# First attention: a shorter step on TensorE, and the absolute value of the scores taken on ScalarE

### What is the reference?

```python
def stick_breaking_attention(q, k, v):
    ...
        z = jnp.einsum('bhqd,bhkd->bhqk', q_blk, k_blk,
                       preferred_element_type=jnp.float32) * inv_sqrt_d
        ...
        mask = s_idx < t_idx
        log1m = jnp.where(mask, -jax.nn.softplus(z), 0.0)
        excl = lax.cumsum(log1m, axis=3, reverse=True) - log1m
        a = jnp.where(mask, jnp.exp(jax.nn.log_sigmoid(z) + excl), 0.0)
        outs.append(jnp.einsum('bhqk,bhkd->bhqd', a, v_blk.astype(jnp.float32)))
    return jnp.concatenate(outs, axis=2).astype(q.dtype)
```

### What was edited?

The loop on TensorE has 10 steps in place of 11, those on ScalarE and VectorE 11 in place of 12. In step i TensorE now does the scores of pair i, the values of pair i-2 and last the sums of pair i-1. ScalarE writes |z| from PSUM into tile 0 and takes exp with a scale of -1; VectorE no longer computes 2 max(z, 0) from z, and its max waits for ScalarE's absolute value. The probabilities are those of pair i-1, the output copy and its low part those of pair i-3.

```diff
--- before.py
+++ after.py
@@ -759,16 +759,16 @@
             pe.wait_ge(maskr_ready, 2)
             pe.wait_ge(proj_taken, 16)
             pe.wait_ge(v_taken, 4)
-            for i in range(PAIRED + 3):
-                if 2 <= i < PAIRED + 2:
-                    args(i - 2)
+            for i in range(PAIRED + 2):
                 if i < PAIRED:
                     if i >= 3:
 
                         pe.wait_ge(prob_ready, i - 2)
                     scores(i)
-                if i >= 3:
-                    weighted(i - 3)
+                if i >= 2:
+                    weighted(i - 2)
+                if 1 <= i <= PAIRED:
+                    args(i - 1)
 
             def project(m):
 
@@ -1134,21 +1134,26 @@
                     ahead(n, f)
 
 
-            for i in range(PAIRED + 4):
+            for i in range(PAIRED + 3):
                 if i < PAIRED:
                     e = att[:, i % 2, 0, :, :]
+                    act.wait_ge(z_done, i + 1)
+                    if i >= 2:
+
+                        act.wait_ge(lp_ready, i - 1)
+                    fn(e, ps[:, 2 * (i % 3):2 * (i % 3) + 2, 0:384], ACT.Abs).then_inc(absz_ready, 1)
                     act.wait_ge(absz_ready, i + 1)
-                    order(fn(e, e, ACT.Exp))
+                    order(fn(e, e, ACT.Exp, scale=-1.0))
                     fn(e, e, ACT.Ln, bias=1.0).then_inc(log_ready, 1)
-                if 2 <= i < PAIRED + 2:
-                    m = i - 2
+                if 1 <= i <= PAIRED:
+                    m = i - 1
                     act.wait_ge(arg_done, m + 1)
                     if m >= 2:
 
                         act.wait_ge(o_done, m - 1)
                     fn(att[:, m % 2, 2, :, :], ps[:, 2 * (m % 3):2 * (m % 3) + 2, 0:384], ACT.Exp).then_inc(prob_ready, 1)
-                if i >= 4:
-                    m = i - 4
+                if i >= 3:
+                    m = i - 3
                     act.wait_ge(o_done, m + 1)
                     fn(mixT_hi[:, m, :], wk(2 + m % 2)[:, 0:T], ACT.Copy).then_inc(oT_hi, 1)
             for n in (N_WO, N_WO + 1):
@@ -1426,21 +1431,20 @@
                 for s in range(TT):
                     ve.tensor_copy(v[:, s, i * COLS:(i + 1) * COLS], acc[:, s, i * COLS:(i + 1) * COLS]).then_inc(v_taken, 1)
 
-            for i in range(PAIRED + 4):
+            for i in range(PAIRED + 3):
                 if 1 <= i <= PAIRED:
                     t = att[:, (i - 1) % 2, 1, :, :]
                     dve.wait_ge(log_ready, i)
                     ve.tensor_tensor(t, t, att[:, (i - 1) % 2, 0, :, :], ALU.add).then_inc(lp_ready, 1)
                 if i < PAIRED:
                     z, t = ps[:, 2 * (i % 3):2 * (i % 3) + 2, 0:384], att[:, i % 2, 1, :, :]
-                    dve.wait_ge(z_done, i + 1)
+                    dve.wait_ge(absz_ready, i + 1)
                     if i >= 2:
 
                         dve.wait_ge(arg_done, i - 1)
                     order(ve.tensor_scalar(t, z, 0.0, None, ALU.max))
-                    ve.scalar_tensor_tensor(att[:, i % 2, 0, :, :], t, -2.0, z, ALU.mult, ALU.add).then_inc(absz_ready, 1)
-                if i >= 4:
-                    m = i - 4
+                if i >= 3:
+                    m = i - 3
                     dve.wait_ge(oT_hi, m + 1)
                     ve.tensor_tensor(mixT_lo[:, m, :], wk(2 + m % 2)[:, 0:T], mixT_hi[:, m, :].bitcast(F32), ALU.subtract)\
                       .then_inc(oT_ready, 1)
```

### What did one profiled run look like?

The page is one execution under the profiler, slowest core; times in us unless marked ns, Lnnn a source line. Parts: engine busy times, 40 slices in busy tenths (PEclk is TensorE's granted clock), DMA queues, the critical chain, the costliest instruction groups (busy, mean ns, idle before and its releaser), DMA issues.

```text
span 1197.5 us, 14902 instructions
## 1 busy us (share of the span) xinstructions
PE 971.9 (81%) x5929; PEld 702.8 (59%) x5929; DVE 487.5 (41%) x745; ACT 374.5 (31%) x632; POOL 1.9 (0%) x7
## 2 busy tenths in 40 slices
PE   5799999699678999999689887977677767776763
PEld 4799899599456898998579764423131313131311
DVE  3656656644545566566556754220101010101010
ACT  3545545554343555455454531000000000000000
POOL 0000000000000000000000000000000000000000
PEclk9899999899998999999899998988887888788877
DMA  9554555455104355555240685999999999999994
GB/s 359 183 209 170 185 206 162 136 167 203 53 1 157 142 182 180 199 183 183 91 175 1 239 331 208 416 421 421 421 421 421 421 422 421 422 421 422 421 422 169
DMA packets 93159, 310.29 MB, mean 259 GB/s; under 512 B 2496, under 2 KB 3520, under 8 KB 92992
## 3 DMA queue, kind: packets, MB, share of 16 engines
q1 hardware_dynamic: 92688, 308.17, 66.1%
q0 software_dynamic: 432, 1.57, 0.4%
HBM read 308.68 MB, written 1.05 MB: 259 GB/s over the span
## 4 chain that ended last, share of the span: by engine, by line
PE 58%; DMA 16%; DVE 12%; SPq 6%; ACT 5%; issue 3%; DVEq 0%; ACTq 0%
PE ps L594 13%; DMA ring<-in_w_exp_down 13%; PE ps L595 13%; PE ps L596 13%; PE ps L968 6%; SPq L555 6%; PE ps L951 4%; DMA ring<-in_w_exp_up 2%; PE ps L988 2%; PE ps L980 2%; DVE w_lo L1368 2%; DVE hT_lo L1341 1%; ACT h L1018 1%; PE ps L613 1%; ACT w_hi L1076 1%
## 5 line engine op out<-in xcount | busy, mean ns | idle before, releaser
L1354 DVE TENSOR_TENSOR w_lo<-ring,w_hi 128x1024 fp32r<-128x1024 f32 x162 | 195.3, 1224 | 114.1 <-ACT w_hi L1061 114.1
L594 PE MATMUL ps<-hT_hi,w_hi 128*128 128x256 f32 x736 | 212.5, 289 | 10.2 <-DVE hT_lo L1341 7.9
L595 PE MATMUL ps<-hT_lo,w_hi 128*128 128x256 f32 x736 | 210.2, 286 | 0.0
L596 PE MATMUL ps<-hT_hi,w_lo 128*128 128x256 f32 x736 | 210.1, 286 | 0.0
L1061 ACT ACTIVATE w_hi<-ring 128x1024 fp32r<-128x1024 f32 x162 | 168.9, 1053 | 73.2 <-PE ps L596 67.5
L968 PE MATMUL ps<-ring,x 128*32 128x512 f32 x992 | 139.7, 712 | 58.7 <-DMA ring<-in_w_exp_up 49.7
L594 PEld LDWEIGHTS ps<-hT_hi,w_hi 128*128 128x128 f32 x736 | 143.2, 195 | 13.4 <-issue 11.0
L595 PEld LDWEIGHTS ps<-hT_lo,w_hi 128*128 128x128 f32 x736 | 143.3, 195 | 0.8 <-issue 0.2
L596 PEld LDWEIGHTS ps<-hT_hi,w_lo 128*128 128x128 f32 x736 | 143.2, 195 | 0.0
L980 PE MATMUL ps<-ring,moe 128*32 128x512 f32 x512 | 83.4, 788 | 53.8 <-DMA ring<-in_w_exp_down 51.1
L968 PEld LDWEIGHTS ps<-ring,x 128*32 128x32 f32 x992 | 34.7, 124 | 156.4 <-issue 78.5
(11 more groups left out here) (241 smaller groups left out, 1050.9 us busy)
## 6 DMA issues: line engine op xcount, KB each, us to landing
ring<-in_w_exp_down SPq DMA_DIRECT2D x32, 2048.0 KB, 23.0
ring<-in_w_exp_gate SPq DMA_DIRECT2D x31, 2048.0 KB, 22.8
ring<-in_w_exp_up SPq DMA_DIRECT2D x31, 2048.0 KB, 23.0
ring<-in_w_up SPq DMA_DIRECT2D x16, 2048.0 KB, 7.8
ring<-in_w_down SPq DMA_DIRECT2D x16, 2048.0 KB, 7.8
ring<-in_w_in SPq DMA_DIRECT2D x6, 2048.0 KB, 8.6
ring<-in_w_kv SPq DMA_DIRECT2D x4, 2048.0 KB, 9.4
ring<-in_w_q SPq DMA_DIRECT2D x2, 2048.0 KB, 9.8
```

Of the source, the lines that this page charges most:

```text
L594: mm(out, a_hi, b_hi, start=start, stop=False, skip_group_check=True)
L595: mm(out, a_hi, b_lo, start=False, stop=False, skip_group_check=True)
L596: return mm(out, a_lo, b_hi, start=False, stop=stop, skip_group_check=True)
L1354: ve.tensor_tensor(w_lo[:, f, :].rearrange("p (k w) -> p k w", k=KD), src, w_hi[:, f, :].rearrange("p (k w) -> p k w", k=KD).bitcast(F32), ...
```

### How fast was the old version?

| what | before |
| --- | --- |
| time, median of 3 | 1203.42 us |
| profiled execution: time, span | 1199.25 us, 1197.5 us |
| first attention, first scores to first product with w_o | 306.13 to 357.16 us of the span |
| TensorE busy between 306 and 357 us, granted clock | 35.58 us, 0.93 |
| VectorE busy, ScalarE busy between 306 and 357 us | 25.02 us, 21.10 us |
| DMA share between 306 and 357 us, and between 357 and 420 us | 0.00, 0.40 |
| VectorE, each of max, difference and softplus sum of a pair | 0.95 us |
| ScalarE, exp and ln of a pair | 0.84 us each |
| ScalarE, probabilities of a pair, from PSUM | 0.80 us |
| ScalarE, output copy of a pair; VectorE, its low part | 0.38 us; 0.42 us |
| idle time of ScalarE before exp, waiting for the difference | 31.9 us in 8 waits |

### Faster or slower?

About level: a run takes 0.48% less time than it did.

The changed kernel takes 1196.74 us (median of 11 runs) against 1203.37 us (median of 11 runs of the kernel before, taken beside it). The ratio is 0.9952, with a 95% interval of 0.9938 to 0.9965: about 5.8 us faster by the ratio and 6.6 us by the medians, where 10.6 us were forecast. The profiled execution took 1195.11 us, with a span of 1193.3 us.

A forecast was written before the change was run, and what follows sets the result against it. No engine was taken as full; a chain of waits bounds each attention step. First sums 7.2 us, two steps of 4.1, five of 4.5 and 2.5 make 40.4 against 51.0, giving 1192.8 us, range 1190.6 to 1196.

The forecast's parts named there:

- one chain close a step of the old attention: Old attention: scores, max, difference, exp, ln, probabilities and again scores set the step of 5.85 us, with no engine full.
- Probabilities, output copy, low part, softplus sum, sums, next probabilities, 4.5 us: Changed attention: this new loop closes a step, at the 4.5 us read from the old kernel's end (350.16 to 354.67).
- The attention, forecast at 40.4 us: Whole attention up to the product with w_o: 40.4 us, against 51.0 before, so 10.6 us less.
- first sums done: Start of the changed attention: the first sums are done about 7.2 us after the stage starts.
- two steps: Early in the changed attention, before output copies begin: two steps of 4.1 us, TensorE's time for scores, values and sums.
- 2.5 us at the end: End of the changed attention: 2.5 us to the product with w_o.
- everything behind it moves forward by as much: Stages behind the attention: all start earlier by the attention's full 10.6 us.
- No load and no other engine held the later stages back: Behind the attention: the next weights are already there, and expert loads start when ring slots are freed.

### Why was the prediction right about the attention and wrong about the total?

The direction was right, the size was not: 10.6 us less was forecast (1192.8 us, range 1190.6 to 1196), and the kernel takes 1196.74 us, 5.8 us less by the ratio 0.9952 and 6.6 us less by the medians. A clock of 0.5 below is half of TensorE's full clock, 1.2 GHz in place of 2.4; the experts are the last stage, whose weights are streamed.

- **The cause of the gain was read rightly, the old step only in part.** The prediction had one chain close a step of the old attention: scores, max, difference, exp, ln, probabilities and the next scores. The trace of the kernel before shows it in its first full steps, where VectorE's max waited 1.15 us for the scores (5.84 us a step). In the later ones (5.90 us) max came straight behind the softplus sum, and the step closed without TensorE: softplus sum, max, difference, exp, ln, probabilities, output copy and the low part of the output. No engine was full in either. Taking the absolute value on ScalarE removes the difference and takes max out of both. This edit alone gave a step of 4.71 us and a kernel of 1197.3 us, nearly all of the change's effect. The new order of steps alone kept the step at 5.90 us and gave 1203.7 us, no faster. The main cause of the measured gain is therefore the shorter chain of a step. The prediction treated both edits as one and did not see that the order adds little: with it the step went from 4.71 to about 4.6 us.
- **The new step was sized rightly.** "Probabilities, output copy, low part, softplus sum, sums, next probabilities, 4.5 us" measured 4.6 to 4.7 us. The attention, forecast at 40.4 us, took 40.69 us in the profiled execution, and the forecast's other terms came out too: first sums done after 7.1 us (7.2 forecast), two steps of 4.02 us (4.1) and 2.5 us at the end.
- **The step that failed was "everything behind it moves forward by as much".** No load and no other engine held the later stages back, as it said, but TensorE ran them at a lower granted clock. The stage from the attention's end to the experts grew from 387.53 to 394.55 us with unchanged code, as the time at a clock of 0.5 in it went from 30.7 to 47.8 us. With TensorE's idle time filled by matmuls of zeros in both kernels, that stage took 384.20 us in both, at a clock of 1.00, and the experts started 10.41 us earlier. That places this loss with the clock. Over all executions the mean granted clock of the whole kernel points the same way: 0.918 before, 0.911 changed, and with the idle time filled 0.929 and 0.934. The clock of 0.93 in the attention was at hand when the forecast was made, and it took every later stage as fixed in length.
- **A second part of the loss is in the attention.** Two of four profiled executions of the changed attention (two with idle time filled behind it, two without) had 6.8 us at a clock of 0.5 near its start and took 43.5 us, not 40.7: the first sums over a softplus tile took 2.93 us in place of 1.56, and ScalarE's third absolute value came 2.8 us later. The attention of before took 51.0 us in three traces with 6.8 us at 0.5, and 51.9 us in one with 13.7 us, 6.8 of them in that same place. There TensorE stands idle before its scores anyway (8.2 us in five waits for the probabilities), and the slow clock cost 0.9 us in place of 2.8. The shorter chain hid less of it.
- **The end of the kernel is not what took most of it.** Behind the experts stands a loop over further expert passes, all of them skipped with these inputs. With it removed from both kernels, they still lie only 6.5 us apart (1196.85 and 1190.37 us).

The Trainium skill, page "TensorE: Matmul & The Clock Gate", section "Part 1: The HAM clock gate", says that the halved clock is the state without activity, that activity lifts it, and that one kernel can see different numbers of slow matmuls from run to run. The traces agree: filling TensorE's idle time took the stretches at 0.5 behind the attention from 30.7 and 47.8 us to 3.4 us, and of the four executions of the changed attention, whose code is the same up to there, two have none of them and two have 6.8 us.

What stays open: why the stretches add up to more behind a shorter attention. The three largest idle gaps of TensorE from the attention to the second block are the same in the kernel before and the changed one (2.62, 3.16 and 9.9 us), yet the three traces without fillers and with a short attention have 41 to 48 us at 0.5 and the three with a long one 31 to 34 us. Six single executions do not settle whether that is the denser work ahead or the moments at which the gaps fall. With the idle time filled in both kernels, the medians (8.1 us apart with the loop over further passes, 7.5 without) also stay below the 10.4 us of the trace, while the best runs lie 10.1 and 10.5 us apart; without fillers the best runs lie 3.5 and 3.1 us apart. Only one execution of each kernel is profiled, so how the median ones lose the difference is not shown.

The 7.0 us that the stage behind the attention lost are also more than the 4 us by which the medians miss the forecast: the profiled execution of the kernel before, at 1199.25 us, was 4 us faster than its median. The nearest trace to a median one is that of the new order alone, whose step is as long (5.90 us) and which took 1203.73 us, with 52.33 us for the attention and 390.44 us behind it. Against the changed kernel without the loop, which has its slow clock in the same place early in the attention (43.53 and 392.54 us), 8.8 us are gained in the attention and 2.1 us lost behind it. As an estimate from these two, the 4 us are missing about half in the attention and half behind it; no trace of a median execution of the kernel before shows it.

### What carries over to other kernels?

Look for the ring that closes a software pipeline: the sequence of operations, each queued behind the other on its engine or waiting for its result, that comes back to where it began. There can be two of nearly the same length, as here (5.84 and 5.90 us), and an edit has to shorten both. Time a new ring with rows where its sequence already stands. Here a new order of steps brought nothing while the ring was whole. Where the granted clock is below 1, a gain in one stage can be partly given back in later stages of unchanged code: widen the forecast towards a smaller gain. To find out whether a missing gain went to the clock, fill the idle time of both kernels in the same way and compare when the next stage starts. And see whether the profiled execution is a typical one: here it was 4 us off the median.

### What did the runs show that was not expected?

- Adding 99 matmuls of zeros to the kernel before, where TensorE stood idle, made it faster: ratio 0.9979 (0.9965 to 0.9994), with the stage behind the attention at 384.20 us in place of 387.53.
- Behind the last expert TensorE stands 6.0 to 6.3 us before its last matmul, with no engine or load that the profile shows to wait for, and in one execution (of the changed kernel with its idle time filled) 13.47 us. With the loop over further passes taken out, although all its passes are skipped, the kernel before takes 1196.85 us in place of 1202.80 us (ratio 0.9951). The Trainium skill, page "Runtime: NRT & Kernel Launch", section "Instruction fetch mechanics", says that a taken branch out of the loaded part of the code stalls until that code has been fetched. This is in keeping with the traces: the execution with the 13.47 us has 31 packets of instruction loads on queue q8, where the kernel before with its idle time filled has 28. Which code is fetched they don't show.
